# Split products for the wide scores, reordered first tiles and later evictions in the token mixer of a streaming-encoder layer

## The chip, the cores and the metric

One core of one Trainium2 chip runs the whole layer in one launch. The metric is device time in microseconds (us), median of the runs shown. "PE" is TensorE, "ACT" ScalarE, "DVE" VectorE, "POOL" GpSimd, "SP" SyncE, which here issues the loads of the weights.

## The reference

256 tokens of width 2048, one layer, all float32. What is computed:

```python
h = rmsnorm(x, g_pre_mix)
m_qk, m_v, m_o, m_if, a_q, a_k, a_v, merge = split(h @ w_in)
m_q, m_k = split(silu(causal_dwconv(m_qk)))              # conv width 4
hm = head_rmsnorm(mlstm_chunkwise(m_q, m_k, m_v, i_pre, logsigmoid(f_pre)))
y_m = (sigmoid(m_o) * hm) @ w_branch_m
ha = head_rmsnorm(diff_attention(a_q, a_k, a_v, lam)) * 0.8
y_a = ha @ w_branch_a
x = x + rmsnorm((g_m * y_m + g_a * y_a) @ w_out, g_post_mix)
u = causal_dwconv(rmsnorm(x, g_pre_ffn) @ w_up)          # conv width 3
x = x + rmsnorm((gelu(gate) * val) @ w_down, g_post_ffn)
```

8 mLSTM heads and 8 attention heads (each with two softmax maps), head width 256; the mLSTM is evaluated as one masked product over all 256 positions.

## The kernel before, in words

**Split products.** Every weight product is made of three passes over PE: both operands are split into a high part (rounded by a copy to fp32r, `w_hi`, `h_hi`) and a rest (`w_lo`, `h_lo`), and `three` (L1465 to L1469) does high x high, high x rest, rest x high. Some small products instead take plain fp32 operands: scores of attention (L1676, L1677), scores of the mLSTM (L1700) and all transposes.

**Units.** Weights come in units of 128x1024 elements (512 KB) into a ring of four buffers `raw`. For unit n ACT copies the buffer to `w_hi` (L634), DVE writes the rest to `w_lo` (L1005, "rest" below), PE does its 24 passes of 256 columns (channel units) or 12 of 512 columns (token units). SP loads unit n + 4 into a buffer once DVE has written the rest of unit n. The lookahead is three: in step u, ACT and DVE treat unit u + 3. ACT's split in step u waits until PE has finished unit u - 1; PE's unit u waits for the rest of unit u.

**The mixer's turns.** The input projection runs in 4 turns of 64 units, each turn for two heads of each branch. Eight units are one chunk of 512 columns: attention q (units 0 to 7), k (8 to 15), v (16 to 23, tokens), mLSTM q (24 to 31), k (32 to 39), v (40 to 47, tokens), output gate (48 to 55), merge gate (56 to 63). Chunks take PSUM banks 0 and 1 or 2 and 3 in turn. Turn one (g = 0) is written out, turns two to four are one loop with a register g, on every engine.

**Evictions.** Each engine's program is a written-out list of steps, `mix_turn`; a step does its weight split first, then what `if u == ...` gives it. Each engine works its list strictly in order. The small operations of the heads are hung on fixed steps; what hangs where before: DVE reads attention q from PSUM at step 7 and k at 15 (`by_token`, L1150, a product with the row scales), PE does the attention scores behind unit 17, DVE adds the distance penalty (18, 20), ACT exponentiates (20, 22), DVE combines (21, 23), PE transposes behind 25, ACT and DVE split (26, 27), PE multiplies with v behind 28, ACT squares (29), POOL takes the root, DVE scales into `on` (30), PE transposes behind 34, ACT and DVE split into `ha_hi`, `ha_lo` (37, 38).
For the mLSTM: DVE reads q (31) and k (39) from PSUM into `prob`, ACT makes the convolution's bias terms (31, 32 and 39, 40; L757), DVE adds its taps (32, 33 and 40, 41; `conv_taps`, L1001, six operations per pair of tiles), ACT does tanh (34, 43; L815), DVE multiplies (35, 44; L1001 `qT<-prob,qT`, `kT<-prob,kT`) and writes the gate sums (44, L1253), ACT exponentiates them (45, L821), PE does the scores behind unit 46, DVE multiplies (47), ACT and DVE split (48, 49), PE multiplies with v behind 51, and so on to step 60. `units_done(u)` is the count that says that PE has finished unit u: a read waits for the last unit of its chunk.

**The start.** In turn one the normalised input is made on the way: PE transposes tiles of the input in pairs (`early_tiles`, L1569), the pair of tiles 8 and 9 behind unit 1, 10 and 11 behind unit 2, 12 and 13 behind 3, 14 and 15 behind 4; ACT and DVE make `h_hi` and `h_lo` from them (`early_tile`), and PE's unit u needs tiles 2u and 2u + 1. Up to tile 7 this stands ahead of `mix_turn`.

Of the kernel before, what the change touches and what calls it, by code (L numbers as in the profile page):

```python
# [164 lines left out]
def build_layer(nc, x, w_in, w_branch_m, w_branch_a, w_out, g_post_mix, w_up, w_down, g_post_ffn,  # L165
# [16 lines left out]
    with ctx:  # L182
# [38 lines left out]
        with ExitStack() as under_on:  # L221
            at_lo = sb("at_lo", [P, AT_ALL], F32R, stack=under_on)
        on = sb("on", [P, TB, 2, HD], stack=heads)
# [80 lines left out]
        qk_ready = sem("qk_ready")  # L304
        v_lo_done = sem("v_lo_done")
# [326 lines left out]
        def _(scalar):  # L632
# [128 lines left out]
            def mix_turn(g, first):  # L761
                for u in range(U_MIX):
                    if u or not first:
                        split_ahead(g, U_MIX, BASE_MIX, u, home_mix)
                    if first and 2 <= u < 6:
                        early_tile(2 * u + 4)
                        early_tile(2 * u + 5)
# [4 lines left out]
                    if u in (23, 47):  # L772
                        scalar.wait_ge(pe_done, g * U_MIX + units_done(u))
                        for b in range(TB):
                            ins = copy(v_hi[:, b, :, 0:HD], ps[:, (0 if u == 23 else 2) + b, :].rearrange("p (j c) -> p j c", j=2),
                                       scale=stat[:, X_RS + b:X_RS + b + 1])
                        ins.then_inc(read_v, 1)
                    if u in (20, 22):
                        j = (u - 20) // 2
# [7 lines left out]
                    if u == 26:  # L787
# [3 lines left out]
                    if u == 29:  # L791
# [13 lines left out]
                    if u in (31, 32, 39, 40):  # L805
                        c = 3 if u < 35 else 4
                        dst = qT if c == 3 else kT
                        t0 = 0 if u % 8 == 7 else 2
# [3 lines left out]
                    if u in (34, 43):  # L812
                        dst = qT if u == 34 else kT
                        scalar.wait_ge(conv_sum, g * 4 + (2 if u == 34 else 4))
                        nc.scalar.activation(prob[:].rearrange("p a b -> p (a b)")[:, 0:4 * T],  # L815
                                             dst[:].rearrange("p t c -> p (t c)"), ACT.Tanh, scale=0.5).then_inc(conv_tanh, 1)
                    if u == 45:
# [6 lines left out]
                    if u == 48:  # L824
# [3 lines left out]
                    if u == 52:  # L828
# [8 lines left out]
                    if u == 55:  # L837
# [161 lines left out]
        def _(vec):  # L999
# [163 lines left out]
            def mix_turn(g, first):  # L1163
                for u in range(U_MIX):
                    if u or not first:
                        split_ahead(g, U_MIX, BASE_MIX, u, home_mix)
                    if first and 2 <= u < 6:
                        early_tile(2 * u + 4)
                        early_tile(2 * u + 5)
# [4 lines left out]
                    if u == (11 if first else 7):  # L1174
# [3 lines left out]
                    if u in (18, 20):  # L1178
                        j = (u - 18) // 2
# [8 lines left out]
                    if u in (21, 23):  # L1188
                        j = (u - 21) // 2
# [11 lines left out]
                    if u in (24, 48):  # L1201
                        vec.wait_ge(read_v, g * 2 + (1 if u == 24 else 2))
                        for b in range(TB):
                            ins = stt(v_lo[:, b, :, 0:HD], ps[:, (0 if u == 24 else 2) + b, :].rearrange("p (j c) -> p j c", j=2),
                                      stat[:, X_RS + b:X_RS + b + 1], v_hi[:, b, :, 0:HD].bitcast(F32), ALU.mult, ALU.subtract)
                        ins.then_inc(v_lo_done, 1)
                    if u == 27:
# [4 lines left out]
                    if u == 49:  # L1212
# [4 lines left out]
                    if u == 30:  # L1217
# [13 lines left out]
                    if u in (31, 39):  # L1231
                        by_token(scaled, 1 if u == 31 else 0, g * U_MIX + units_done(u), read_dve)
                    if u in (32, 33, 40, 41):
                        c = 3 if u < 35 else 4
                        t0 = 0 if u % 8 == 0 else 2
# [3 lines left out]
                    if u == 55:  # L1239
                        by_token(og[:], 0, g * U_MIX + units_done(u), read_og)  # L1240
                    if u == 63:
                        by_token(gm[:, ds(g * 4, 4), :], 1, g * U_MIX + units_done(u), read_gm)
                    if u in (35, 44):
                        dst = (qT if u == 35 else kT)[:].rearrange("p t c -> p (t c)")
                        vec.wait_ge(conv_tanh, g * 2 + (1 if u == 35 else 2))
                        stt(dst, flat[:, 0:4 * T], 1.0, dst, ALU.add, ALU.mult).then_inc(qk_ready, 1)
                    if u == 44:
# [8 lines left out]
                    if u == 47:  # L1256
# [6 lines left out]
                    if u == 52:  # L1263
                        vec.wait_ge(m_ss, g + 1)
                        nc.vector.tensor_tensor(den2[:], den2[:], floor2[:], ALU.max).then_inc(m_d2, 1)
                    if u == 54:
# [197 lines left out]
        def _(pe):  # L1464
# [171 lines left out]
            for g in range(TURNS_MIX):  # L1636
                for u in range(U_MIX):
# [30 lines left out]
                    if u == 17:  # L1668
                        pe.wait_ge(read_qk, g * 2 + 2)
                        pe.wait_ge(m_gated, g + 1)  # L1670
                        pe.wait_ge(gates_sb, 1)
                        for j in range(2):
                            for m in range(2):
                                q, k = qT[:, 2 * j + m, :], kT[:, 2 * j + m, :]
                                bank = 4 + 2 * j + m
# [3 lines left out]
                    if u == 25:  # L1679
# [5 lines left out]
                    if u == 28:  # L1685
# [5 lines left out]
                    if u == 34:  # L1691
# [12 lines left out]
                    if u == 51:  # L1704
# [141 lines left out]
```

## Time and profile before

| | |
|---|---|
| median of 3 runs | 1849.13 us (1849.07 to 1849.28) |
| profiled execution | 1849.28 us, span of its trace 1847.5 us |
| granted TensorE clock | 0.999 of full speed |
| PE busy | 99% of the span |
| DVE, ACT, POOL busy | 62%, 48%, 4% |
| DMA | 190 GB/s over the span |

The times are in us from the start of the span. A row of a timeline gives the start, the duration from the start of the first to the end of the last of the instructions that it merges, the engine, the line of the kernel, the operation, out<-in by the program's names, the shape, the count, and in brackets how long the engine was idle before it and what released it. A PE instruction's duration contains its way through the array; the distance from one start to the next is what it costs PE. Likewise an ACT or DVE instruction starts some 0.1 us before the one ahead of it has ended, if it has nothing to wait for.

### The profile page before, as it was taken

What the parts mean: (1) busy time and instruction counts of PE and PEld (TensorE: products, weight loads), DVE (VectorE), ACT (ScalarE), POOL (GpSimd) and SP (SyncE); (2) the same over time, 40 slices, a digit from 0 to 9 for tenths busy, and PEclk for the clock granted to TensorE, in tenths of its full rate; (3) what the DMA queues carried; (4) which work ended last, traced back from release to release, by engine and by line L of the source; (5) the groups of instructions that cost most, each with busy time, mean ns of one, the idle gap of its engine ahead of it and who ended that gap; (6) DMA issues with size and microseconds to landing.
All of it is one profiled execution on the core that took longest, in us unless ns stands there. A gap on an engine that the chain in (4) does not pass through costs nothing.

```text
span 1847.5 us, 35631 instructions
## 1 busy us (share of the span) xinstructions
PE 1837.0 (99%) x13860; PEld 1745.6 (94%) x13860; DVE 1148.7 (62%) x1372; ACT 891.9 (48%) x1172; POOL 68.3 (4%) x92
## 2 busy tenths in 40 slices
PE   9999999999999999999999999999999999999998
PEld 9999999999999999999999889999999999988886
DVE  5766566656665576555555558666667667755555
ACT  6554445444544445444434446555555555544443
POOL 1820000000000000000000000000000000000000
PEclk9999999999999999999999999999999999999999
DMA  7575665666656655665666755666666666665554
GB/s 258 171 204 174 195 180 173 183 186 180 182 172 191 181 177 173 191 194 193 186 198 196 261 187 157 194 190 196 192 194 193 190 195 186 199 217 193 193 192 142
DMA packets 164369, 351.44 MB, mean 190 GB/s; under 512 B 10920, under 2 KB 11456, under 8 KB 163648
## 3 DMA queue, kind: packets, MB, share of 16 engines
q1 hardware_dynamic: 162640, 344.11, 60.6%
q10 hardware_dynamic: 1280, 5.08, 0.7%
q0 software_dynamic: 368, 1.09, 0.3%
q8 instruction: 61, 1.00, 0.2%
q14 instruction: 20, 0.16, 0.0%
HBM read 348.12 MB, written 2.12 MB: 190 GB/s over the span
## 4 chain that ended last, share of the span: by engine, by line
PE 97%; DVE 1%; DMA 1%; issue 1%; ACT 0%; POOL 0%; DVEq 0%; POOLq 0%; ACTq 0%
PE ps L1467 26%; PE ps L1468 26%; PE ps L1469 26%; PE ps L1740 11%; PE ps L1744 6%; PE ps L1700 1%; DMA raw<-in_w_in 0%; PE ps L1548 0%; PE ps L1676 0%; DMA raw<-in_w_out 0%; ACT w_hi L634 0%; PE ps L1557 0%; DVE w_lo L1005 0%; PE ps L1677 0%; PE ps L1505 0%
## 5 line engine op out<-in xcount | busy, mean ns | idle before, releaser
L1005 DVE TENSOR_TENSOR w_lo<-raw,w_hi 128x1024 fp32r<-128x1024 f32 x637 | 777.9, 1228 | 611.4 <-ACT w_hi L634 610.6
L634 ACT ACTIVATE w_hi<-raw 128x1024 fp32r<-128x1024 f32 (+1 forms) x641 | 674.9, 1059 | 739.8 <-PE ps L1469 580.2
L1467 PE MATMUL ps<-h,w_hi 128*128 128x256 f32 x3180 | 880.3, 277 | 1.0 <-DVE h L1001 0.9
L1469 PE MATMUL ps<-h,w_lo 128*128 128x256 f32 x3180 | 878.8, 276 | 0.0
L1468 PE MATMUL ps<-h,w_hi 128*128 128x256 f32 x3180 | 878.8, 276 | 0.0
L1467 PEld LDWEIGHTS ps<-h,w_hi 128*128 128x128 f32 x3180 | 597.1, 188 | 1.7 <-DVE w_lo L1005 1.1
L1468 PEld LDWEIGHTS ps<-h,w_hi 128*128 128x128 f32 x3180 | 597.1, 188 | 0.3
L1469 PEld LDWEIGHTS ps<-h,w_lo 128*128 128x128 f32 x3180 | 597.1, 188 | 0.0
L1740 PE MATMUL ps<-w_hi,ks_hi 128*128 128x512 f32 x448 | 174.5, 389 | 0.0
L1744 PE MATMUL ps<-w_lo,ks_hi 128*128 128x512 f32 x448 | 174.4, 389 | 0.0
L1740 PE MATMUL ps<-w_hi,ks_lo 128*128 128x512 f32 x448 | 138.1, 389 | 0.0
L1740 PEld LDWEIGHTS ps<-w_hi,ks_hi 128*128 128x128 f32 x448 | 84.1, 188 | 17.6
L1740 PEld LDWEIGHTS ps<-w_hi,ks_lo 128*128 128x128 f32 x448 | 84.1, 188 | 17.5
L1744 PEld LDWEIGHTS ps<-w_lo,ks_hi 128*128 128x128 f32 x448 | 84.1, 188 | 17.5
L1467 PE MATMUL ps<-w_hi,h 128*128 128x512 f32 x256 | 100.4, 392 | 0.0
L1468 PE MATMUL ps<-w_lo,h 128*128 128x512 f32 x256 | 99.7, 390 | 0.0
L1469 PE MATMUL ps<-w_hi,h 128*128 128x512 f32 x256 | 99.6, 389 | 0.0
L1001 DVE SCALAR_TENSOR_TENSOR xn<-ps,chan,xn 128x254 f32<-128x254 f32 (+1 forms) x176 | 76.5, 476 | 26.9 <-ACT xn L955 20.2
L1468 PE MATMUL ps<-hm_lo,w_hi 128*128 128x256 f32 x256 | 70.7, 276 | 0.0
L1468 PE MATMUL ps<-ha_lo,w_hi 128*128 128x256 f32 x256 | 70.7, 276 | 0.0
L1469 PE MATMUL ps<-hm_hi,w_lo 128*128 128x256 f32 x256 | 70.7, 276 | 0.0
L1469 PE MATMUL ps<-ha_hi,w_lo 128*128 128x256 f32 x256 | 70.7, 276 | 0.0
(204 smaller groups left out, 1486.9 us busy)
## 6 DMA issues: line engine op xcount, KB each, us to landing
raw<-in_w_in SPq DMA_DIRECT2D x287, 512.0 KB, 3.7
raw<-in_w_up SPq DMA_DIRECT2D x176, 512.0 KB, 4.4
raw<-in_w_down SPq DMA_DIRECT2D x88, 512.0 KB, 4.6
raw<-in_w_branch_m SPq DMA_DIRECT2D x32, 512.0 KB, 4.5
raw<-in_w_branch_a SPq DMA_DIRECT2D x32, 512.0 KB, 4.5
raw<-in_w_out SPq DMA_DIRECT2D x32, 512.0 KB, 4.7
x<-in_x ACTq DMA_DIRECT2D x1, 2048.0 KB, 12.2
gm<-in_channel_rows SPq DMA_DIRECT2D x3, 512.0 KB, 7.4
```

The costliest lines, as they stand in the source:

```text
L634: return nc.scalar.activation(out_ap, in_ap, ACT.Copy, scale=scale)
L1001: return nc.vector.scalar_tensor_tensor(out=out_ap, in0=in0, scalar=scalar, in1=in1, op0=op0, op1=op1)
L1005: nc.vector.tensor_tensor(w_lo[:, at:at + UNIT], raw[:, slot, :], w_hi[:, at:at + UNIT].bitcast(F32), ALU.subtract).then_inc(lo_done, 1)
L1467: nc.tensor.matmul(out_ap, stat_hi, mov_hi, start=start, stop=False, skip_group_check=True)
L1468: nc.tensor.matmul(out_ap, stat_hi, mov_lo, start=False, stop=False, skip_group_check=True)
L1469: return nc.tensor.matmul(out_ap, stat_lo, mov_hi, start=False, stop=stop, skip_group_check=True)
L1700: last = nc.tensor.matmul(ps[:, 4 + j, (0, 256)[s]:(256, 384)[s]], kT[:, 2 * j + dt, s * P:(s + 1) * P], qT[:, 2 * j + dt, s * P:T], start ...
L1740: ins = nc.tensor.matmul(o, a, hi[:, n * 512:(n + 1) * 512], start=first and kslot == 0 and part is ks_hi, stop=last and kslot == 3 and pa ...
L1744: nc.tensor.matmul(o, a, lo[:, n * 512:(n + 1) * 512], start=False, stop=False, skip_group_check=True)
```

## The change

It does three things.

1. **Wide scores as three split products.** Attention: ACT copies the late half of q into `hm_hi[.., 0:P]` (step 12) and k into `ha_hi` (17), DVE subtracts into `hm_lo` (13) and `ha_lo` (18), and the 128x256 products use `three`; the 128x128 ones stay plain fp32. mLSTM: ACT copies q into `hm_hi` (38) and the first half of k into the new tile `m_k0` (46), DVE subtracts (39, 47). PE waits for these in place of, or beside, the earlier semaphores.
2. **Tiles first in turn one.** Tiles 8 to 15 go to steps 1 to 4, ahead of the step's split; before, they stood in steps 2 to 5 behind it.
3. **Evictions one or two steps later**, on PE, ACT and DVE alike. What waits for the last unit of a chunk (`by_token` and the v copies) now stands a step later; the unit it waits for is over when its step begins.

| | before | after |
|---|---|---|
| DVE reads attention q, k | 7 (11 in turn one), 15 | 8 (11), 16 |
| PE attention scores behind unit | 17 | 19 |
| DVE penalty; ACT exp; DVE combine | 18, 20; 20, 22; 21, 23 | 20, 22; 22, 24; 23, 25 |
| v: ACT; DVE | 23, 47; 24, 48 | 25, 48; 26, 49 |
| PE transposes; ACT, DVE split; PE times v | 25; 26, 27; 28 | 27; 28, 29; 30 |
| ACT squares; DVE into `on`; PE transposes | 29; 30; 34 | 31; 33; 35 |
| ACT, DVE `ha_hi`, `ha_lo` | 37, 38 | 37, 38 |
| DVE reads mLSTM q, k | 31, 39 | 32, 40 |
| ACT bias terms | 31, 32; 39, 40 | 32, 33; 40, 41 |
| DVE taps | 32, 33; 40, 41 | 33, 34; 41, 42 |
| ACT tanh; DVE multiply | 34, 43; 35, 44 | 35, 44; 36, 45 |
| DVE gate sums; ACT exp | 44; 45 | 45; 46 |
| PE mLSTM scores; DVE multiply | 46; 47 | 48; 49 |
| ACT, DVE split; PE times v | 48, 49; 51 | 50, 51; 53 |
| ACT squares, DVE max; DVE into `on` | 52, 52; 54 | 54, 54; 56 |
| output gate: DVE read; ACT tanh | 55; 55 | 56; 57 |

The diff of what is new (the moves are those of the table):

```diff
+            m_k0 = sb("m_k0", [P, 2, 4, P], F32R, stack=under_on)
...
 # ACT, and DVE likewise
+                    if first and 1 <= u < 5:
+                        early_tile(2 * u + 6)
+                        early_tile(2 * u + 7)
                     if u or not first:
                         split_ahead(g, U_MIX, BASE_MIX, u, home_mix)
-                    if first and 2 <= u < 6:
-                        early_tile(2 * u + 4)
-                        early_tile(2 * u + 5)
...
 # ACT
+                    if u in (12, 17):
+                        scalar.wait_ge(read_qk, g * 2 + (1 if u == 12 else 2))
+                        copy(lam[:, 3:4], (qT if u == 12 else kT)[:, 0, 0:1])
+                        if u == 12:
+                            ins = copy(hm_hi[:, ds(g * 4, 4), 0:P], qT[:, :, P:T])
+                        else:
+                            ins = copy(ha_hi[:, ds(g * 4, 4), :], kT[:])
+                        ins.then_inc(qk_hi, 1)
+                    if u == 38:
+                        scalar.wait_ge(qk_ready, g * 2 + 1)
+                        copy(lam[:, 3:4], qT[:, 0, 0:1])
+                        copy(hm_hi[:, ds(g * 4, 4), :], qT[:]).then_inc(mq_hi, 1)
+                    if u == 46:
+                        scalar.wait_ge(qk_ready, g * 2 + 2)
+                        copy(m_k0[:, 0, :, :], kT[:, :, 0:P]).then_inc(mk_hi, 1)
...
 # DVE
-                    if u == 15:
-                        by_token(kT[:], 1, g * U_MIX + units_done(u), read_qk)
+                    if u == 16:
+                        by_token(kT[:], 1, g * U_MIX + units_done(15), read_qk)
+                    if u in (13, 18):
+                        vec.wait_ge(qk_hi, g * 2 + (1 if u == 13 else 2))
+                        if u == 13:
+                            ins = nc.vector.tensor_tensor(hm_lo[:, ds(g * 4, 4), 0:P], qT[:, :, P:T],
+                                                          hm_hi[:, ds(g * 4, 4), 0:P].bitcast(F32), ALU.subtract)
+                        else:
+                            ins = nc.vector.tensor_tensor(ha_lo[:, ds(g * 4, 4), :], kT[:],
+                                                          ha_hi[:, ds(g * 4, 4), :].bitcast(F32), ALU.subtract)
+                        ins.then_inc(qk_lo, 1)
+                    if u == 39:
+                        vec.wait_ge(mq_hi, g + 1)
+                        nc.vector.tensor_tensor(hm_lo[:, ds(g * 4, 4), :], qT[:], hm_hi[:, ds(g * 4, 4), :].bitcast(F32),
+                                                ALU.subtract).then_inc(m_lo, 1)
+                    if u == 47:
+                        vec.wait_ge(mk_hi, g + 1)
+                        nc.vector.tensor_tensor(m_k0[:, 1, :, :], kT[:, :, 0:P], m_k0[:, 0, :, :].bitcast(F32),
+                                                ALU.subtract).then_inc(m_lo, 1)
-                    if u in (31, 39):
-                        by_token(scaled, 1 if u == 31 else 0, g * U_MIX + units_done(u), read_dve)
+                    if u in (32, 40):
+                        by_token(scaled, 1 if u == 32 else 0, g * U_MIX + units_done(u - 1), read_dve)
...
 # PE
-                    if u == 17:
-                        pe.wait_ge(read_qk, g * 2 + 2)
+                    if u == 19:
+                        pe.wait_ge(qk_lo, g * 2 + 2)
...
-                                nc.tensor.matmul(ps[:, bank, P:P + T], q[:, P:T], k[:, 0:T], start=True, stop=True)
+                                three(ps[:, bank, P:P + T], hm_hi[:, t, 0:P], hm_lo[:, t, 0:P], ha_hi[:, t, :], ha_lo[:, t, :],
+                                      start=True, stop=True)
                                 last = nc.tensor.matmul(ps[:, bank, 0:P], q[:, 0:P], k[:, 0:P], start=True, stop=True)
...
-                    if u == 46:
+                    if u == 48:
                         pe.wait_ge(qk_ready, g * 2 + 2)
+                        pe.wait_ge(m_lo, g * 2 + 2)
                         pe.wait_ge(a_done, g + 1)
                         for j in range(2):
-                            for s in range(2):
-                                for dt in range(2):
-                                    last = nc.tensor.matmul(ps[:, 4 + j, (0, 256)[s]:(256, 384)[s]],
-                                                            kT[:, 2 * j + dt, s * P:(s + 1) * P], qT[:, 2 * j + dt, s * P:T],
-                                                            start=dt == 0, stop=dt == 1)
+                            for dt in range(2):
+                                t = 2 * j + dt
+                                three(ps[:, 4 + j, 0:T], m_k0[:, 0, t, :], m_k0[:, 1, t, :], hm_hi[:, 4 * g + t, :],
+                                      hm_lo[:, 4 * g + t, :], start=dt == 0, stop=dt == 1)
+                            for dt in range(2):
+                                last = nc.tensor.matmul(ps[:, 4 + j, T:T + P], kT[:, 2 * j + dt, P:T], qT[:, 2 * j + dt, P:T],
+                                                        start=dt == 0, stop=dt == 1)
```

## Rows read from the trace of the kernel before

**Rows 1.** The page, part 1: busy us (share of the span) and instructions.
```profile
PE 1837.0 (99%) x13860; PEld 1745.6 (94%) x13860; DVE 1148.7 (62%) x1372; ACT 891.9 (48%) x1172; POOL 68.3 (4%) x92
```

**Rows 2.** The page, part 4: the chain that ended last, by engine.
```profile
PE 97%; DVE 1%; DMA 1%; issue 1%; ACT 0%; POOL 0%; DVEq 0%; POOLq 0%; ACTq 0%
```

**Rows 3.** PE's timeline, attention scores of turn one: a wide product, a narrow one.
```profile
64.80 0.59 PE L1676 MATMUL ps<-kT,qT 128*128 128x256 f32 x2
65.23 0.38 PE L1677 MATMUL ps<-kT,qT 128*128 128x128 f32 x2
```

**Rows 4.** PE's timeline, two passes of a split product shortly behind transposes.
```profile
21.56 0.28 PE L1467 MATMUL ps<-h,w_hi 128*128 128x256 f32 x1
21.68 0.28 PE L1468 MATMUL ps<-h,w_hi 128*128 128x256 f32 x1
```

**Rows 5.** PE's timeline, turn two: unit 46's first pass, mLSTM scores behind it.
```profile
334.21 0.39 PE L1467 MATMUL ps<-w_hi,h 128*128 128x512 f32 x1
...
336.93 2.78 PE L1700 MATMUL ps<-qT,kT 128*128 128x256 f32 x16
```

**Rows 6.** PE's timeline, turn one: transposes behind units 1 and 3, then unit 4.
```profile
13.14 0.60 PE L1569 MATMUL ps<-chan,gm 128*128 128x128 f32 x4
...
19.67 0.60 PE L1569 MATMUL ps<-chan,gm 128*128 128x128 f32 x4
21.13 0.36 PE L1467 MATMUL ps<-h,w_hi 128*128 128x256 f32 x1 [0.86 <-DVE h L1001]
```

**Rows 7.** ACT's timeline, turn one: splits of units 4 and 5, tiles 8, 9.
```profile
15.85 1.06 ACT L634 ACTIVATE w_hi<-raw 128x1024 fp32r<-128x1024 f32 x1 [0.92 <-DMA raw<-in_w_in]
18.27 1.06 ACT L634 ACTIVATE w_hi<-raw 128x1024 fp32r<-128x1024 f32 x1 [1.36 <-DMA raw<-in_w_in]
19.23 0.82 ACT L634 ACTIVATE h<-ps,chan 128x256 fp32r<-128x256 f32 x2
```

**Rows 8.** DVE's timeline, turn two, steps 30 to 44.
```profile
292.20 1.65 DVE L1221 TENSOR_SCALAR on<-ps,ss 128x256 f32<-128x256 f32 x4
...
295.41 1.23 DVE L1150 TENSOR_TENSOR prob<-ps,chan 128x1024 f32<-128x1024 f32 x1 [0.40 <-PE ps L1469]
...
304.13 0.87 DVE L1001 SCALAR_TENSOR_TENSOR qT<-prob,chan,qT 128x255 f32<-128x255 f32 x2
...
307.01 1.22 DVE L1005 TENSOR_TENSOR w_lo<-raw,w_hi 128x1024 fp32r<-128x1024 f32 x1
309.16 1.23 DVE L1005 TENSOR_TENSOR w_lo<-raw,w_hi 128x1024 fp32r<-128x1024 f32 x1 [0.94 <-ACT w_hi L634]
...
311.44 3.50 DVE L1005 TENSOR_TENSOR w_lo<-raw,w_hi 128x1024 fp32r<-128x1024 f32 x3
314.86 1.65 DVE L1001 SCALAR_TENSOR_TENSOR ha_lo<-ps,chan,ha_hi 128x256 f32 x4
...
332.99 1.22 DVE L1001 SCALAR_TENSOR_TENSOR kT<-prob,kT 128x1024 f32<-128x1024 f32 x1
334.40 0.42 DVE L1253 TENSOR_TENSOR prob<-neg_g,shp 128x256 f32<-128x256 f32 x1 [0.20 <-issue]
```

**Rows 9.** ACT's timeline, turn two, steps 31 to 45.
```profile
296.89 1.09 ACT L757 ACTIVATE qT<-prob,chan 128x256 f32<-128x256 f32 x2 [3.14 <-DVE prob L1150]
297.89 1.05 ACT L634 ACTIVATE w_hi<-raw 128x1024 fp32r<-128x1024 f32 x1
...
307.12 1.06 ACT L815 ACTIVATE prob<-qT 128x1024 f32<-128x1024 f32 x1 [5.21 <-DVE qT L1001]
308.09 2.95 ACT L634 ACTIVATE w_hi<-raw 128x1024 fp32r<-128x1024 f32 x3
...
335.57 1.50 ACT L821 ACTIVATE prob<-prob,um 128x256 f32<-128x256 f32 x4 [2.82 <-DVE prob L1254]
```

**Rows 10.** DVE's timeline, turn one: rest to rest over a pair of taps.
```profile
115.89 1.22 DVE L1005 TENSOR_TENSOR w_lo<-raw,w_hi 128x1024 fp32r<-128x1024 f32 x1
...
119.72 1.22 DVE L1005 TENSOR_TENSOR w_lo<-raw,w_hi 128x1024 fp32r<-128x1024 f32 x1
```

More of the change, by code:

```diff
@@ L222, in build_layer @@
             at_lo = sb("at_lo", [P, AT_ALL], F32R, stack=under_on)
+        with ExitStack() as under_on:
+            m_k0 = sb("m_k0", [P, 2, 4, P], F32R, stack=under_on)
         on = sb("on", [P, TB, 2, HD], stack=heads)
@@ L304, in build_layer @@
         qk_ready = sem("qk_ready")
+        qk_hi = sem("qk_hi")
+        qk_lo = sem("qk_lo")
+        mq_hi = sem("mq_hi")
+        mk_hi = sem("mk_hi")
+        m_lo = sem("m_lo")
         v_lo_done = sem("v_lo_done")
@@ L771, in mix_turn @@
                         gate_exponents()
-                    if u in (23, 47):
-                        scalar.wait_ge(pe_done, g * U_MIX + units_done(u))
+                    if u in (12, 17):
[6 more added lines that the diff above has]
+                        ins.then_inc(qk_hi, 1)
+                    if u in (25, 48):
+                        scalar.wait_ge(pe_done, g * U_MIX + units_done(23 if u == 25 else 47))
                         for b in range(TB):
-                            ins = copy(v_hi[:, b, :, 0:HD], ps[:, (0 if u == 23 else 2) + b, :].rearrange("p (j c) -> p j c", j=2),
+                            ins = copy(v_hi[:, b, :, 0:HD], ps[:, (0 if u == 25 else 2) + b, :].rearrange("p (j c) -> p j c", j=2),
                                        scale=stat[:, X_RS + b:X_RS + b + 1])
                         ins.then_inc(read_v, 1)
-                    if u in (20, 22):
-                        j = (u - 20) // 2
+                    if u in (22, 24):
+                        j = (u - 22) // 2
                         scalar.wait_ge(a_max, g * 2 + (j + 1))
@@ L786, in mix_turn @@
                         ins.then_inc(a_exp, 1)
-                    if u == 26:
+                    if u == 28:
                         scalar.wait_ge(a_probT, g + 1)
@@ L823, in mix_turn @@
                         ins.then_inc(m_w, 1)
-                    if u == 48:
+                    if u == 50:
                         scalar.wait_ge(m_at, g + 1)
@@ L1164, in mix_turn @@
                 for u in range(U_MIX):
+                    if first and 1 <= u < 5:
+                        early_tile(2 * u + 6)
+                        early_tile(2 * u + 7)
                     if u or not first:
                         split_ahead(g, U_MIX, BASE_MIX, u, home_mix)
-                    if first and 2 <= u < 6:
-                        early_tile(2 * u + 4)
-                        early_tile(2 * u + 5)
                     if first and u in early_steps:
@@ L1173, in mix_turn @@
                         gate_sums()
-                    if u == (11 if first else 7):
+                    if u == (11 if first else 8):
                         by_token(qT[:], 0, g * U_MIX + units_done(7), read_qk)
-                    if u == 15:
-                        by_token(kT[:], 1, g * U_MIX + units_done(u), read_qk)
-                    if u in (18, 20):
-                        j = (u - 18) // 2
+                    if u == 16:
[17 more added lines that the diff above has]
+                                                ALU.subtract).then_inc(m_lo, 1)
+                    if u in (20, 22):
+                        j = (u - 20) // 2
                         vec.wait_ge(a_score, g * 2 + (j + 1))
@@ L1187, in mix_turn @@
                         nc.vector.tensor_scalar(mx[:, j, :, :], mx[:, j, :, :], -SCALE_A, None, ALU.mult).then_inc(a_max, 1)
-                    if u in (21, 23):
-                        j = (u - 21) // 2
+                    if u in (23, 25):
+                        j = (u - 23) // 2
                         vec.wait_ge(a_exp, g * 2 + (j + 1))
@@ L1238, in mix_turn @@
                         ins.then_inc(conv_sum, 1)
-                    if u == 55:
-                        by_token(og[:], 0, g * U_MIX + units_done(u), read_og)
+                    if u == 56:
+                        by_token(og[:], 0, g * U_MIX + units_done(55), read_og)
                     if u == 63:
                         by_token(gm[:, ds(g * 4, 4), :], 1, g * U_MIX + units_done(u), read_gm)
-                    if u in (35, 44):
-                        dst = (qT if u == 35 else kT)[:].rearrange("p t c -> p (t c)")
-                        vec.wait_ge(conv_tanh, g * 2 + (1 if u == 35 else 2))
+                    if u in (36, 45):
+                        dst = (qT if u == 36 else kT)[:].rearrange("p t c -> p (t c)")
+                        vec.wait_ge(conv_tanh, g * 2 + (1 if u == 36 else 2))
                         stt(dst, flat[:, 0:4 * T], 1.0, dst, ALU.add, ALU.mult).then_inc(qk_ready, 1)
-                    if u == 44:
+                    if u == 45:
                         vec.drain()
@@ L1255, in mix_turn @@
                         ins.then_inc(m_arg, 1)
-                    if u == 47:
+                    if u == 49:
                         vec.wait_ge(m_w, g + 1)
@@ L1684, in _ @@
                         last.then_inc(a_probT, 1)
-                    if u == 28:
+                    if u == 30:
                         pe.wait_ge(a_at_lo, g + 1)
```

45 lines of the change are left out of this document (23 added, 22 removed).

## The prediction

> **What bounds the kernel now.** I read the page first, then the chain that ended last, then PE's timeline in the mixer, then the two eviction engines' timelines beside it. PE is busy 99% of the span [rows 1] and makes 97% of the chain [rows 2], so a change counts only through PE: fewer PE cycles, or PE made to wait. What matters about VectorE (DVE) and ScalarE is therefore not their mean load (62% and 48%) but whether, step by step, they deliver before PE asks.
>
> **Split products.** A plain fp32 product of 128x256 is recorded as two passes and occupies PE for 0.43 us, from the start of one to the start of the narrow product behind it [rows 3]. A pass of a split product with 256 columns starts 0.12 us after the one before it just behind plain fp32 work [rows 4]; in a steady unit twelve passes of twice the width take 2.72 us, 0.113 us per 256 columns [rows 5]. The new passes stand between narrow fp32 products, so I take 0.118: three cost 0.354 and save 0.076 to 0.08 of each wide product. With 0.113 it would be 0.09. There are 4 wide products in the attention scores and 4 in the mLSTM scores of each turn, 32 in all: 32 x 0.078 = **2.5 us saved**, ends 2.3 and 3.0. Nothing hides this, PE has no gaps.
>
> The Trainium skill, "FP8 and Floating Point Precision", section "TensorE Precision Notes", has true fp32 as four passes through the array. By that alone the change drops one pass of four: a quarter of 0.43 us, so 3.4 us over 32 products, and the total would be 0.9 us lower. The rows speak for less, since a split pass costs more than a quarter of 0.43.
>
> **Tiles first in turn one.** At 21.13 PE starts unit 4 after 0.86 us idle; it waited for tile 8 of the normalised input [rows 6]. The tile's transposes began at 13.14 [rows 6], but ScalarE made its copy at 19.23, behind the weight split that waited until 18.27 for its load [rows 7]. Put one step earlier and ahead of the split, tiles 8 and 9 (0.82 us) fall into the 0.92 us that ScalarE sat idle before 15.85 [rows 7], so they cost nothing. Tiles 10 and 11 then come just after 16.91, in the 1.36 us before 18.27. Tiles 12 to 15 now wait for transposes behind units 3 and 4 ahead of their splits; that delays the split for unit 7 by about 0.6 us, which PE needs 3 us later. Unit 4 starts at about 20.1, behind the transposes of 19.67 [rows 6]: **1.0 us saved** (0.9 to 1.1). SP's loads hang on DVE's rests of the splits; only the one behind unit 7's is later, by the same 0.6 us, and it fills a buffer whose split is due several units on.
>
> **The later evictions.** Each engine does its weight split first and then that step's eviction. Before, VectorE's read of conv bank q stood at step 31, waited for the end of unit 31 and started right at it (295.41) [rows 8]; its steps 32 and 33 had the convolution. Now the read is at step 32, behind a split that itself can only begin at that moment. From the end of unit 31 to unit 46 PE does the same work in both kernels, so its times of before can stand as due times. I follow the two engines through turn two, with the distances of the rows: each full-width VectorE operation takes 1.14 us of its queue (three in 3.42, from 311.44 to 314.86) [rows 8], a pair of convolution tiles 2.88 (304.13 to 307.01) [rows 8], four quarter-width ones 1.57 (1.65 less the overlap of 0.08) [rows 8].
>
> 1. ScalarE's split 295.41 to 296.47; VectorE's rest from 296.50, the read of the bank 297.64 to 298.87; ScalarE's bias terms 0.25 later (295.41 + 1.23, then 296.89) [rows 8, 9], the next split 1.00 behind [rows 9], 300.12 to 301.17; VectorE's rest of unit 36 at 301.20.
> 2. VectorE without a gap: rest 1.14, the four multiplies to `on` (moved here from step 30) 1.57, taps 2.88, rest 1.14, taps 2.88: 310.81. Tanh 0.11 later, ScalarE's next split 0.97 later, VectorE's rest 1.07 after that (307.01, 307.12, 308.09, 309.16) [rows 8, 9]: 312.96.
> 3. Rest, the q multiply, two rests, four of `ha_lo`, rest, the **new** subtraction for q, rest: 1.14 + 1.14 + 2.28 + 1.57 + 3 x 1.14 = 9.55, so 322.51. The read of bank k ends at 323.74.
> 4. Terms 0.25, split 1.00, rest 1.07: 326.06. Rest, taps, rest, taps: 8.04, so the rest for unit 46 starts at 334.10 and ends at 335.32. PE began unit 46 at 334.21 [rows 5]. **PE waits about 1.1 us.**
> 5. Rests of units 47 and 48 at 335.24 and 336.38, the k multiply 337.52, the gate sums 1.41 later, the exponentials 1.17 later, ScalarE's split of unit 50 1.41 after (1.50 less 0.09), the rest 1.07 later at 342.58 [rows 8, 9]. Behind it stands the **new** subtraction for k, half width, an estimated 0.65 us: it ends at 344.4. The scores wait for it. They began at 336.93 behind unit 46 [rows 5]; behind unit 48, two units of 2.72 us later, that is 342.37. **PE is 2.0 us late in all**, with the semaphore 2.05.
>
> The second figure contains the first, since this stretch of VectorE's queue is not paced by PE. In turn one, written out without loop registers, rest and taps take 3.83 us (115.89 to 119.72) [rows 10] against 1.14 + 2.88 = 4.02: four times 0.19 less, so 1.3 late at most, and I take 1.2. Sum: 3 x 2.05 + 1.2 = **7.3 us lost**, ends 0 (if the cover holds after all) and 9.
>
> Costed at nothing, with their cover: the new q and k copies at steps 12 and 17 and subtractions at 13 and 18: the last ends a split (1.06), a rest (1.14) and itself (1.23) behind unit 17, some 3.5 us, and PE asks for it two units (5.44) behind; without that cover the attention scores would wait. The v copies at 25 and 48, the softmax steps, `at_hi`, `at_lo`, `on` and the gates keep their distance or have over 2 us. ScalarE's new copies at 38 and 46 (1.06 and 0.6 us) stand while it waits for VectorE. POOL does the same work, and its root has one unit more than before (asked for two steps behind the squares, not one). SP's load behind the late rest of unit 46 (335.3) fills the buffer of unit 50, whose split comes at 341.5.
>
> **Sum.** Profiled execution 1849.28 - 2.5 - 1.0 + 7.3 = 1853.1; it lies 0.15 above the median of the three runs, so 1853.0 against 1849.13. A measurement of this kernel can tell about 0.2%, 3.7 us, from no change; the forecast is just beyond it.
>
> **Rivals.**
> - *The cover holds* (0.2): VectorE reaches the rest of unit 46 and the k subtraction in time, because an idle stretch that I let stand in points 2 to 4 closes. For it: VectorE is busy 62% only, and before no rest in the mixer was ever late. Against it: points 2 and 3 are an unbroken queue, each term measured. Then -3.5: 1845.6, within the bound; with split passes at 0.113, 1845.1, faster. It decides at a chain 2 us shorter.
> - *A shorter queue* (0.15): the two later turns' queue runs as short as turn one's, 1 us per turn or less: 4 x 1.0 lost, 1849.6.
> - *More waits* (0.1): the rests of units 38 and 45 come within 0.3 us of PE's need by the same working; if loop registers or the extra semaphores cost 0.1 at each of ten places, PE loses 3 us per turn: 1857.6.
> - *A pass of four saved* (0.05): each split pass costs exactly one fp32 pass, so 32 x 0.108 = 3.5 in place of 2.5: 1852.0. This is the skill's rule named above.
>
> **Numbers.** Forecast case 0.5, spread 1851 to 1855. Its upper half and a little more, with "more waits", is slower by over 0.2% (above 1852.8): 0.3 + 0.1, and some of the edge, 0.43. Faster by over 0.2% (below 1845.4) is half of the first rival: 0.11. The rest is within: 0.46. The range takes the forecast's spread and "a shorter queue" in and leaves "the cover holds" and the worst of "more waits" out: 1847.5 to 1855.5.
>
> **What would show it.** In the new profile: PE idle before a split product, released by VectorE's rest of the split, at unit 46 of turns two to four, a token unit, and again ahead of the mLSTM scores, released by the subtraction that writes `m_k0`; together 2 us per turn. The wide fp32 records gone, the score stage of attention at 2.3 us where it was 2.6. No idle time of PE near 21 us. The forecast is wrong if PE has no waits of over 0.2 us in turns two to four, or if they stand elsewhere (ahead of the attention scores, say).

## The result, and the profile after

The changed kernel takes 1852.42 us (median of 20 runs, 1851.61 to 1853.49) against 1849.33 for the kernel before in runs on the same chip: ratio 1.0016, 95% interval 1.0010 to 1.0023. It is slower by 0.16%, just less than the 0.2% named as the bound; the interval reaches past it. One of the 20 runs of the kernel before took 3110.95 us and stands alone; the medians do not feel it. Its profiled execution took 1852.02 us, its span is 1850.0, 2.5 above the span of before.

The page's busy line and its chain by engine, which answer to [rows 1, 2]:

```profile
PE 1837.1 (99%) x13892; PEld 1746.3 (94%) x13892; DVE 1163.2 (63%) x1388; ACT 904.7 (49%) x1200; POOL 71.0 (4%) x92
...
PE 92%; DVE 3%; issue 2%; DVEq 2%; ACT 1%; DMA 0%; ACTq 0%; POOL 0%; POOLq 0%; SPq 0%
```

PE's busy sum is the same to 0.1 us and tells nothing of where 2.5 us came from. The chain tells more. PE's share fell from 97% to 92%, and DVE, its queue (DVEq) and "issue" took what it lost, so stretches of DVE's work now stand in for PE's.

PE's view of its waits in the changed kernel (us in total, times, longest):

```profile
PE ps L1506 <- issue: 2.0, 4, 0.7
PE ps L1506 <- DVE w_lo L1027: 1.6, 3, 0.5
PE ps L1596 <- DVE kT L1044: 1.2, 1, 1.2
PE ps L1544 <- DVE xn L1072: 0.8, 2, 0.6
```

The last two stand in the kernel before as well. The first two are new: three waits for the rest of a split, and four that the view puts down to "issue". PE's timeline of turn two shows one of each; it answers to [rows 5]:

```profile
333.15 0.39 PE L1508 MATMUL ps<-w_hi,h 128*128 128x512 f32 x1
334.06 0.50 PE L1506 MATMUL ps<-w_hi,h 128*128 128x512 f32 x1 [0.52 <-DVE w_lo L1027]
334.39 0.39 PE L1507 MATMUL ps<-w_lo,h 128*128 128x512 f32 x1
...
342.35 0.28 PE L1508 MATMUL ps<-h,w_lo 128*128 128x256 f32 x1
343.32 0.36 PE L1506 MATMUL ps<-hm_hi,m_k 128*128 128x256 f32 x1 [0.70 <-issue]
```

334.06 is unit 46. From 333.15 it would have followed at 333.38, so PE was 0.68 us late; the bracket says 0.52 because it counts from the modelled end of the pass ahead. 343.32 is the first product of the mLSTM scores, 0.86 late behind unit 48. What "issue" stands for there is plain in DVE's timeline of the same stretch:

```profile
331.99 0.88 DVE L1023 SCALAR_TENSOR_TENSOR kT<-prob,chan,kT 128x253 f32<-128x253 f32 x2 [0.17 <-issue]
332.78 3.49 DVE L1027 TENSOR_TENSOR w_lo<-raw,w_hi 128x1024 fp32r<-128x1024 f32 x3
336.19 1.22 DVE L1023 SCALAR_TENSOR_TENSOR kT<-prob,kT 128x1024 f32<-128x1024 f32 x1
...
341.39 1.23 DVE L1027 TENSOR_TENSOR w_lo<-raw,w_hi 128x1024 fp32r<-128x1024 f32 x1 [1.48 <-ACT w_hi L641]
342.53 0.68 DVE L1215 TENSOR_TENSOR m_k<-kT,m_k 128x512 fp32r<-128x512 f32 x1
```

The subtraction for k ends at 343.21 and the scores begin at 343.32: they waited for it. The rest of unit 46 is the first of the three from 332.78, and ends at 334.00.

**Where the time went.** I compared the end of every unit in the two traces. The difference (after minus before), by its steps in turns one to four:

| stretch | per turn | sum |
|---|---|---|
| tiles, up to unit 4 of turn one | | -0.98 |
| attention scores | -0.28 | -1.12 |
| units 36 to 38, no wait | +0.31 | +1.24 |
| mLSTM scores and waits (units 44 to 49) | +0.09, 1.40, 1.27, 1.27 | +4.03 |
| end of the mixer | | +3.17 |
| start of the product with `w_out` | | -0.46 |
| later, to the end | | -0.22 |

The first row is two things: the first four units end 0.1 to 0.2 us later in this trace than in that of before, and from unit 3 to unit 4 the tiles win 1.09. The first offset is anything from 0.4 us early to level in the traces below, of kernels with the same first steps, so it is no effect of the change. A kernel below that has no waits shows -0.35 per turn for the mLSTM scores alone, so the waits with PE's restart behind them are 0.44, 1.75, 1.62 and 1.62, together 5.4 us. The -0.46 is a wait of 0.47 at 1099.15 in the kernel before (for DVE, L1337) that this run lacks. Of the experiments below one has such a wait there and the others have none. The parts of the change that they hold do not tell them apart, so I take it for chance; that is not shown.

The first tiles, in ACT's and PE's timelines of turn one, for [rows 6, 7]:

```profile
14.66 0.85 ACT L641 ACTIVATE h<-ps,chan 128x256 fp32r<-128x256 f32 x2
15.55 1.06 ACT L641 ACTIVATE w_hi<-raw 128x1024 fp32r<-128x1024 f32 x1
17.26 0.84 ACT L641 ACTIVATE h<-ps,chan 128x256 fp32r<-128x256 f32 x2 [0.65 <-PE ps L1608]
18.24 1.06 ACT L641 ACTIVATE w_hi<-raw 128x1024 fp32r<-128x1024 f32 x1
```
```profile
19.80 0.60 PE L1608 MATMUL ps<-chan,gm 128*128 128x128 f32 x4
20.16 0.36 PE L1506 MATMUL ps<-h,w_hi 128*128 128x256 f32 x1
```

Tiles 8 and 9 are copied at 14.66 instead of 19.23, and unit 4 begins at 20.16 instead of 21.13, with no idle time.

The attention scores of turn one, PE's timeline, for [rows 3]:

```profile
69.75 0.36 PE L1506 MATMUL ps<-ha_hi,hm_hi 128*128 128x256 f32 x1
69.95 0.28 PE L1507 MATMUL ps<-ha_lo,hm_hi 128*128 128x256 f32 x1
70.07 0.29 PE L1508 MATMUL ps<-ha_hi,hm_lo 128*128 128x256 f32 x1
70.20 0.38 PE L1718 MATMUL ps<-kT,qT 128*128 128x128 f32 x2
70.34 0.36 PE L1506 MATMUL ps<-ha_hi,hm_hi 128*128 128x256 f32 x1
```

One group of a wide and a narrow product takes 0.59 us, from 69.75 to 70.34. The first pass behind a plain fp32 product costs 0.20, the two behind it 0.12 and 0.13, the narrow product only 0.14; before, they were 0.43 and 0.22.

### The profile page after: what moved, and what is told of

Its sections match the earlier page's. It is cut to its first block, busy times and chain, and to the rows that moved or that the text cites. A ratio compares the mean times of both kernels' runs of the same rounds, so it can differ in the third digit from the quotient of the medians.

```text
span 1850.0 us, 35739 instructions
## 1 busy us (share of the span) xinstructions
PE 1837.1 (99%) x13892; PEld 1746.3 (94%) x13892; DVE 1163.2 (63%) x1388; ACT 904.7 (49%) x1200; POOL 71.0 (4%) x92
## 3 DMA queue, kind: packets, MB, share of 16 engines
q0 software_dynamic: 368, 1.09, 0.3%
## 4 chain that ended last, share of the span: by engine, by line
PE 92%; DVE 3%; issue 2%; DVEq 2%; ACT 1%; DMA 0%; ACTq 0%; POOL 0%; POOLq 0%; SPq 0%
PE ps L1506 24%; PE ps L1507 24%; PE ps L1508 24%; PE ps L1784 11%; PE ps L1788 6%; DVEq L1182 1%; ACT w_hi L641 1%; DVE w_lo L1027 1%; DVE qT L1023 1%; DMA raw<-in_w_in 0%; DVE kT L1023 0%; DVE prob L1172 0%; PE ps L1587 0%; PE ps L1608 0%; DVE ha_lo L1023 0%
```

## The experiments

Eight kernels, in two groups, each group on a chip of its own; each shares its runs of the kernel before (medians 1848.99 and 1849.12, 33 runs each).

### Tiles alone

The kernel before, with part 2 of the change only, on ACT and DVE:

```diff
+if first and 1 <= u < 5:
+    early_tile(2 * u + 6)
+    early_tile(2 * u + 7)
 if u or not first:
     split_ahead(g, U_MIX, BASE_MIX, u, home_mix)
-if first and 2 <= u < 6:
-    early_tile(2 * u + 4)
-    early_tile(2 * u + 5)
```

> The kernel before with only the tiles moved (steps 1 to 4, ahead of the split). Both theories: PE's idle time before unit 4 (0.86 us at 21.13) is gone, unit 4 starts at about 20.16, every later unit of the mixer ends 0.98 us earlier than in the kernel before, 1848.3 us. If the tiles pay with a later wait, the lead is smaller than 0.98 us by unit 9.

Measured: 1847.70 us (1847.14 to 1848.56), ratio 0.9994 (0.9984 to 1.0003). The unit ends are 1.1 us earlier from unit 4 of turn one and stay so to the end of the mixer, to 0.01 us. The interval of the ratio contains 1, so the times alone do not show the gain; for 1.1 us the trace is the finer measure.

### Everything later, no split products

The changed kernel with the plain fp32 scores of before; DVE's step 40 waits for `qk_ready` in addition, since q is no longer copied out of `qT` ahead.

```diff
-three(ps[:, bank, P:P + T], hm_hi[:, t, 0:P], hm_lo[:, t, 0:P], ha_hi[:, t, :], ha_lo[:, t, :], start=True, stop=True)
+nc.tensor.matmul(ps[:, bank, P:P + T], q[:, P:T], k[:, 0:T], start=True, stop=True)
...
-if u == 47:
-    vec.wait_ge(mk_hi, g + 1)
...            # all new copies and subtractions are gone
```

> The changed kernel without the split products: plain fp32 scores at the new places, no copies and no subtractions for them, all evictions at their later steps. Queue theory (PE waits because the work that VectorE has in its queue between the reading of the mLSTM q bank and the scores is too long): the queue is 1.14 us shorter at unit 46 and 1.8 us shorter at the scores, so no wait of PE above 0.2 us in turns two to four; 1849.6 us (1.0 won by the tiles, 1.2 lost by the slower spacing of passes behind the transposes of unit 35). Rival, the later steps alone make PE wait: waits of about 0.7 us at unit 46 and 0.8 us at the scores stay, 1854.6 us.

Measured: 1849.77 us (1849.15 to 1850.32), ratio 1.0003 (0.9993 to 1.0012). No wait at unit 46 or at the scores in any turn. The steps alone, without the new subtractions, do not make PE wait. Two small losses stand in the unit ends: +0.31 per turn at units 36 to 38 again, and +0.18 per turn around the plain scores, now behind unit 48.

### The subtraction for q moved inside the queue

```diff
-if u == 39:
+if u == 47:
     vec.wait_ge(mq_hi, g + 1)
     nc.vector.tensor_tensor(hm_lo[:, ds(g * 4, 4), :], qT[:], hm_hi[:, ds(g * 4, 4), :].bitcast(F32), ALU.subtract)
...            # the subtraction for k follows
```

> The changed kernel with the subtraction for the mLSTM q moved from step 39 to step 47, just ahead of the one for k. Queue theory: the wait at unit 46 (0.68 to 0.69 us) goes, the one at the scores (0.73 to 0.86) grows by as much, to about 1.5 us; the ends of the units behind the scores stay where they are within 0.1 us per turn, 1852.4 us. Rival, each wait is a cost of its own: the first goes and the second stays at 0.8, 1849.9 us.

Measured: 1852.08 us (1851.76 to 1852.77), ratio 1.0017 (1.0008 to 1.0026), as the changed kernel. PE's timeline of turn two, at the scores:

```profile
341.18 0.28 PE L1507 MATMUL ps<-h,w_lo 128*128 128x256 f32 x1
342.85 0.36 PE L1505 MATMUL ps<-hm_hi,m_k 128*128 128x256 f32 x1 [1.39 <-issue]
```

The wait at unit 46 is gone and the one at the scores has grown from 0.86 to 1.55: 5.7 us over the four turns against 5.4. Per turn the ends behind the scores differ from those of the changed kernel by +0.23, -0.12, 0 and +0.14, so the expected 0.1 was passed in three turns; the 0.23 of turn one is no longer wait but slower passes in units 49 and 50. The rival, whose time was 1849.9, falls. Whether this 1.14 us stands in step 39 or in step 47 moves the wait and does not remove it; it matters that it is there.

### Everything in steps where DVE is idle

Split products and tiles as in the change; attention and convolution back at the steps of before, the transposes of `on` behind unit 34, and both mLSTM subtractions in step 45, behind the gate sums: q from step 39, k from step 47 with its copy now at 45. The copy and the subtraction of the attention k stand in step 16, and the attention scores again behind unit 17.

```diff
-if u == 33:
+if u == 30:
     vec.wait_ge(a_rs, g + 1)
...
-if u in (32, 40):
-    by_token(scaled, 1 if u == 32 else 0, g * U_MIX + units_done(u - 1), read_dve)
+if u in (31, 39):
+    by_token(scaled, 1 if u == 31 else 0, g * U_MIX + units_done(u), read_dve)
...
-if u == 39:
+if u == 45:
     vec.wait_ge(mq_hi, g + 1)
...
-if u == 47:      # the subtraction for k follows that for q
     vec.wait_ge(mk_hi, g + 1)
```

> Split products and early tiles, but the evictions of attention and of the convolution at the steps of the kernel before; k's copy and subtraction in step 16, scores of attention behind unit 17; the subtractions for the mLSTM q and k both in step 45, where VectorE was idle for 1.5 us before, scores of the mLSTM behind unit 48 as in the changed kernel. Queue theory: no wait of PE above 0.2 us in any turn; 0.28 us won by each of 8 score stages, 1.0 by the tiles, nothing lost behind the transposes (they are back behind unit 34): 1846.1 us, ratio 0.9983. Rival, the added copies and subtractions cost PE time wherever they stand: waits of about 1 us per turn at the scores or at a unit in 46 to 50, 1850 us.

Measured: 1845.47 us (1844.99 to 1846.31), ratio 0.9981 (0.9972 to 0.9990): faster than both kernels. In the mixer there is no wait, and the differences of the unit ends are clean: -0.28 per turn at the attention scores, 0 between units 31 and 44, -0.35 at the mLSTM scores. So the 32 split products are worth 4 x 0.63 = 2.5 us. The mixer ends 4.0 us earlier than before: 2.5, 1.1 for the tiles, and 0.36 by which this trace is ahead at the very first unit, which belongs to no part of the change. DVE's timeline of turn two has the two subtractions done more than 4 us before the scores, which begin at 340.09:

```profile
334.11 1.22 DVE L1211 TENSOR_TENSOR hm_lo<-qT,hm_hi 128x1024 f32 x1
335.24 0.69 DVE L1214 TENSOR_TENSOR m_k<-kT,m_k 128x512 fp32r<-128x512 f32 x1
335.85 2.35 DVE L1027 TENSOR_TENSOR w_lo<-raw,w_hi 128x1024 fp32r<-128x1024 f32 x2
338.56 1.23 DVE L1027 TENSOR_TENSOR w_lo<-raw,w_hi 128x1024 fp32r<-128x1024 f32 x1 [0.36 <-ACT w_hi L641]
```

The two take up idle time: where the last row has 0.36 us of it, DVE in the kernel before was idle for 1.48. At `w_out` this profiled run gives 0.5 back in a wait of 0.9 us:

```profile
PE ps L1783 <- DVE h L1375: 0.9, 1, 0.9
```

### Only the convolution back

```diff
-if u in (33, 34, 41, 42):
+if u in (32, 33, 40, 41):
     c = 3 if u < 35 else 4
...
-if u in (36, 45):
+if u in (35, 44):
```

> The changed kernel, with only the steps of the convolution (its eviction, taps, tanh and multiply, and the gate sums and exponentials) put back to where they stood before; the split products, the attention steps and the late transposes stay as in the changed kernel. Queue theory (from the end of unit 31 on VectorE works through one unbroken queue; what counts is how much work stands in it, and the order inside it only moves the place of the waits): PE still waits 1.5 to 1.9 us per turn, at other units (37 and 45 as well as 46) and ahead of the mLSTM scores; 1852.0 to 1853.5 us, span near 1850. Rival (the convolution's one step of delay is what makes the rests late): PE waits less than 0.3 us per turn, 1847 to 1848 us, span near 1845.5.

Measured: 1851.51 us (1850.69 to 1852.58), ratio 1.0013 (1.0004 to 1.0022). The wait has moved to unit 45, as these rows of turn two show:

```profile
330.26 0.39 PE L1508 MATMUL ps<-w_hi,h 128*128 128x512 f32 x1
331.61 0.50 PE L1506 MATMUL ps<-w_hi,h 128*128 128x512 f32 x1 [0.96 <-DVE w_lo L1027]
```

There PE starts 1.12 us late in turn two, as expected at another unit than before; at units 37 and 46 and ahead of the scores, which the expectation also named, there is no such wait. Slower passes and waits together are 1.6 us in each of turns two to four, against 1.9 to 2.1 in the changed kernel. The queue theory holds in kind, and its rival (waits under 0.3) falls. In size it was off: the waits alone are 1.2 to 1.3 us per turn where 1.5 to 1.9 were expected, and the time is 0.5 us below the expected band. The theory had taken the order inside the queue to be free. That the read of the bank, placed in the step in which its unit ends, lets the queue start better packed is my reading of it, not tested alone.

### Only the attention steps back

All attention steps up to the multiplies into `on` go back, on PE, ACT and DVE. This takes the four multiplies to `on` out of the queue behind unit 31; nothing of the mLSTM is touched, the transposes stay behind unit 35.

```diff
-if u == 33:
+if u == 30:
     vec.wait_ge(a_rs, g + 1)
...
-if u == 31:
+if u == 29:
     scalar.wait_ge(a_num, g + 1)
```

> The changed kernel, with only the attention steps put back to where they stood before, so that the four multiplies to on (1.57 us of VectorE) leave the queue behind unit 31; the late transposes behind unit 35, the convolution one step later, the scores behind unit 48 and all split products stay. Queue theory: the waits of turns two to four (1.54 to 1.68 us of PE per turn, of which 0.7 at unit 46) fall by 1.57, so no wait at unit 46 and 0 to 0.2 ahead of the scores, and turn one's 0.4 goes; 1847.0 to 1847.8 us, span near 1845. Rival (convolution's delay is the cause): 1852 us, waits as in the changed kernel.

Measured: 1847.17 us (1846.56 to 1847.47), ratio 0.9989 (0.9980 to 0.9998). The waits of the four turns are now 0, 0.18, 0.06 and 0.04 us in place of 0.44, 1.75, 1.62 and 1.62. In turns two to four each has fallen by 1.56 to 1.58, the 1.57 us of DVE's list that those four multiplies take [rows 8]. The other attention steps that moved back with them stand ahead of the end of unit 31; that the multiplies are what counts rests on this agreement in size. What is left is the last margin: the subtraction for k ends at 340.99, the scores begin at 341.10, and from 340.87 they would have come at 340.98.

```profile
340.31 0.68 DVE L1215 TENSOR_TENSOR m_k<-kT,m_k 128x512 fp32r<-128x512 f32 x1
```
```profile
340.87 0.28 PE L1508 MATMUL ps<-h,w_lo 128*128 128x256 f32 x1
341.10 0.35 PE L1506 MATMUL ps<-hm_hi,m_k 128*128 128x256 f32 x1
```

### The transposes of `on`, behind unit 35 and behind 36

Both on the kernel with everything in idle steps (`e5_in_idle` in the expectations), which has no waits in the mixer to hide anything.

```diff
-if u == 34:
+if u == 35:        # the second kernel: 36
     pe.wait_ge(a_on, g + 1)
     heads_out().then_inc(a_onT, 1)
```

> e5_in_idle with one edit: the transposes of on stand behind unit 35 instead of 34. It has no waits that could hide or take in a slower spacing. Theory one (the 0.31 us per turn that the changed kernel loses between units 35 and 39 belongs to the place of these transposes: 118 ns per 256-column pass behind them instead of 113, until unit 39): 4 x 0.31 = 1.2 us more than e5_in_idle, 1846.7 us, span 1845.0. Theory two (the slow spacing comes with the later evictions on the other engines, which read PSUM at that time): no more than 0.2 us above e5_in_idle, 1845.5 us, span 1843.8.

Measured: 1846.70 us (1846.34 to 1847.50), 1.2 above its base (a kernel of the other group; the two medians of the kernel before differ by 0.13). The unit ends show the +0.31 in every turn at units 36 to 38, and no other difference but 0.3 us at the very first unit. The span rose less, by 0.7 to 1844.5, because this run has no wait at `w_out`.

> e5_in_idle with the transposes of on behind unit 36 instead of 34. Under theory one (the place counts, and the spacing recovers where an odd unit starts, as the traces so far show it at 25, 27, 29, 39, 49 and 61): either units 37 and 38 are slow, 0.2 us per turn, 1846.3 us, span 1844.6, or, if only places behind an odd unit are slow, nothing is lost, 1845.5 us, span 1843.8. Theory two: as e5_in_idle, 1845.5.

Measured: 1845.30 us (1844.88 to 1846.21), ratio 0.9981 (0.9972 to 0.9990), the same as its base. The 0.31 is gone in every turn. PE's timelines behind the transposes, first the changed kernel (behind unit 35), then this one (behind 36):

```profile
305.74 0.36 PE L1506 MATMUL ps<-h,w_hi 128*128 128x256 f32 x1
305.95 0.28 PE L1507 MATMUL ps<-h,w_hi 128*128 128x256 f32 x1
306.06 0.28 PE L1508 MATMUL ps<-h,w_lo 128*128 128x256 f32 x1
...
308.30 0.28 PE L1506 MATMUL ps<-h,w_hi 128*128 128x256 f32 x1
```
```profile
307.27 0.37 PE L1505 MATMUL ps<-h,w_hi 128*128 128x256 f32 x1
307.47 0.28 PE L1506 MATMUL ps<-h,w_hi 128*128 128x256 f32 x1
307.59 0.28 PE L1507 MATMUL ps<-h,w_lo 128*128 128x256 f32 x1
...
308.73 0.28 PE L1505 MATMUL ps<-h,w_hi 128*128 128x256 f32 x1
```

From the second pass on, 305.95 to 308.30 is 20 passes, 0.1175 us each; 307.47 to 308.73 is 11, 0.1145 each. The steps of the engines around it are the same in these two kernels and their base, so between them it is the place of the transposes among the units that counts. That the later evictions on the other engines slow PE is refuted: they are not in these two kernels, and the 0.31 is. Why one place is slow and its neighbour is not, these runs do not tell.

## Why the prediction was right, and where its terms were off

The forecast of 1853.0 us was 0.6 above the 1852.4 measured, which lies in its range; against the kernel before, +3.9 was forecast and +3.1 measured. The likeliest case came true, slower by the waits of the mLSTM queue.

- **Split products, -2.5.** Measured -2.5: -0.28 and -0.35 per turn in the kernel without waits, 0.079 per wide product against 0.078. The total was right, its parts were not, and that is in part luck: the three passes behind a narrow product take 0.45 (0.20, 0.12, 0.13), not 0.354, and so by themselves more than the 0.43 that they replace, while the narrow product behind them costs 0.14 where it cost 0.22. Only the group as a whole, 0.59 where it was 0.07 more, may be compared. The rival of a pass of four saved gave 3.5, and the measured 2.5 speaks against it. By the rule of the Trainium skill named there ("FP8 and Floating Point Precision", section "TensorE Precision Notes") this part would have been priced at 3.4 us; here the measurement decides. It does not refute the count of passes, which no trace here shows (a plain fp32 product is recorded as two): a quarter of 0.43 is 0.108, and the split passes cost 0.113 to 0.20. The 2.5 is also net of the move of the mLSTM scores from behind unit 46 to behind unit 48, which alone costs the plain ones 0.18 per turn.
- **Tiles, -1.0.** Measured -0.98 in the trace of the change, 1.09 from unit 3 to unit 4, and -1.1 alone. Unit 4 was forecast at about 20.1 and began at 20.16.
- **The queue, points 1 to 5.** The end of unit 31 is 1.14 us earlier than before in this trace, so 1.14 is taken off each forecast time. The rest of unit 46 was to end at 335.32 - 1.14 = 334.18 and ended at 334.00; the subtraction for k at 344.4 - 1.14 = 343.26 and ended at 343.21. The steps of two engines, followed over 48 us with durations of the old trace, came out within 0.2 us at both places. The new half-width subtraction, estimated at 0.65, took 0.68.
- **The due times: this step failed.** The text says that "from the end of unit 31 to unit 46 PE does the same work in both kernels, so its times of before can stand as due times". It does the same work, but 0.31 us slower, behind the transposes that the change moves by one unit. So PE asked later: unit 46 was due at 333.38, not 334.21 - 1.14 = 333.07, and its wait was 0.68, not 1.1; 0.31 of the difference is this, and DVE was 0.18 early. The due time of the scores has a second slip: it counts two units of 2.72 us behind unit 46, but unit 48 takes 2.82 in the kernel before too. By the scores the slower passes make no difference: 0.31 of them and 1.75 of waits are 2.06 us in turn two, against the forecast's 2.05, because DVE and not PE sets the time of the scores. In turns three and four it is 1.93.
- **Turn one.** 1.2 was forecast, 0.31 + 0.44 = 0.75 measured. That the queue of turn one is shorter was right; that it is only 0.85 shorter was not, it is 1.3. This is the term of the sum that was mis-sized most. Whether the missing loop registers are the reason was not tried.
- **Sum of the queue:** 5.4 + 1.24 = 6.7 against 7.3. With the other two terms the mixer ends 3.2 later, where the forecast has 3.8; the wait at `w_out` that one profiled run has and the other lacks makes it 2.5 in the spans.
- **What was costed at nothing** stayed at nothing: the copies and subtractions ahead of the attention scores, the tiles 10 to 15, the v copies. No wait stands there.
- **The rivals.** "The cover holds" needed a chain 2 us shorter. It was tried: with 1.57 us taken out of the queue 0.3 us of waits is left over four turns, so its price was right; its point of decision, 2 us, was 1.6 to 1.75, or with the 0.31 of slower passes 1.9 to 2.1. "A shorter queue", 1 us per turn or less in all turns, fell: turns two to four lose 1.93 to 2.06 and only turn one less than 1. "More waits" stood on the rests of units 38 and 45 being within 0.3 us of PE's need; they came in time in the changed kernel, and the wait did go to unit 45 once the convolution was moved back.

That the change loses time by waits for DVE's queue is shown, and the queue was made too long by two things together: 1.57 us of multiplies moved into it and 1.8 us of new subtractions put there (1.14 + 0.68). Without the new ones there is no wait, without the moved ones nearly none; together they go past the slack by 1.6 to 1.75 us per turn. The convolution's later steps add a smaller part: with them back, slower passes and waits are 0.3 to 0.45 us less in each of turns two to four.

"Unbroken" has a limit that the forecast had right and the word hides: DVE is idle inside this queue, for 2.27 and 0.94 us behind the q bank, 2.25 behind the k bank and 1.48 ahead of the rest of unit 50. Each time it waits for a split of ACT that stood in ACT's list behind something that waited for DVE, as these rows of the changed kernel in turn two show, DVE, ACT, DVE:

```profile
296.51 1.22 DVE L1172 TENSOR_TENSOR prob<-ps,chan 128x1024 f32<-128x1024 f32 x1
```
```profile
297.92 1.10 ACT L764 ACTIVATE qT<-prob,chan 128x256 f32<-128x256 f32 x2 [2.58 <-DVE prob L1172]
```
```profile
299.99 1.23 DVE L1027 TENSOR_TENSOR w_lo<-raw,w_hi 128x1024 fp32r<-128x1024 f32 x1 [2.27 <-ACT w_hi L641]
```

This idle time moves with the chain and does not shorten it, so the sum has to run through both lists. Work that is not on the chain can stand in it, as the two subtractions in step 45 partly do.

## What to carry to other kernels

On an engine that works a written-out list in order, a mean load of 63% says little about a single delivery: add up the list from the last point where the engine waited for PE to each delivery, with the hand-overs to a second engine and back. Idle time inside such a hand-over does not restart the count. Put new work where the list does have slack before its delivery is due: here ahead of the end of unit 31 for the multiplies, and in step 45 for the subtractions. Moving evictions later is free only where the list has slack behind them. When a wait vanishes or moves, look at the next delivery of the same queue before counting it as won.

## What was not expected of the hardware

- The 256-column passes start every 0.118 us instead of 0.113 in some units, whole units long for the most part. Behind plain fp32 work it depended on the place: transposes behind units 34 and 36 cost nothing afterwards; behind 35 they cost 0.31 us in all four turns of five kernels, and it ended where unit 39 starts. The sixth kernel with them there (the convolution moved back) was rid of it one unit later in turns two and three, at a restart of 0.10 us (308.44 in turn two); in turn four the same restart changed nothing. So the place alone does not settle it, and neither does fp32 work: units 24 and 48, the first channel units behind token units, are slow in every turn of every kernel here, with none just ahead of them. The cause is open.
- A restart behind a wait has its own price: the second pass of 512 columns came 0.10 us later than in a steady unit (334.06 to 334.39 is 0.33, otherwise 0.23).
- Plain fp32 scores moved from behind unit 46 to behind unit 48 cost 0.18 us per turn, with slow passes in units 49 and 50; the split ones, in the same place, had these in only one turn of one kernel (turn one with the subtraction for q moved).
